# First block's feed-forward on a joined operand, its scaling moved to GpSimd, and a reordered final norm

### What does this kernel compute?

```python
def rms_norm(x, g):                      # both blocks
    return x * rsqrt(mean(x * x) + 1e-6) * g

def first_block(x, ...):                 # 256 tokens, width 1024
    ...                                  # dilated attention, convolution, gates
    h = rms_norm(x, norm_ffn_pre[layer])
    u = h @ w_up[layer].astype(h.dtype)                     # 1024 x 5632
    u = causal_depthwise_conv(u, ffn_conv_w[layer], ffn_conv_b[layer])   # 3 taps
    u_gate, u_val = jnp.split(u, 2, axis=-1)
    f = jax.nn.gelu(u_gate, approximate=True) * u_val
    y = f @ w_down[layer].astype(f.dtype)                   # 2816 x 1024
    x = x + rms_norm(y, norm_ffn_post[layer])
    return x

def second_block(x, ...):
    x = x + 0.5 * swiglu(rms_norm_2(x, ffn1_norm[l]), ...)  # silu(h @ w1) * (h @ w3) @ w2
    ...                                                     # RWKV-7 and forgetting attention
    x = x + 0.5 * swiglu(rms_norm_2(x, ffn2_norm[l]), ...)
    return rms_norm_2(x, final_norm)
```

### Which lines change?

In the first feed-forward, gates 1 to 10 and values 1 to 9 now go through the joined operand as in the other two; the first gate and value and the last value stay as they were (`narrow`). So GpSimd has a new `feed(0)` that scales in place, ScalarE copies the second half, and ScalarE's tap and VectorE's convolution wait for GpSimd. On VectorE the split of the next chunk stands between the evacuation and the convolution, and another between the product and its low part. The order of the calls for the other two feed-forwards is kept. In the final norm, VectorE scales the first token tile ahead of the last residual, and ScalarE scales its half of that tile inside the second tile's root. The diff, whole:

```diff
--- before.py
+++ after.py
@@ -326,11 +326,15 @@
 
         def low_count(k, side, i):
 
-            return 2 * (FPAIRS - 1) * (k - 1) + 2 * (i - 1) + side + 1
+            return 2 * (FPAIRS - 1) * k - (k > 0) + 2 * (i - 1) + side + 1
 
         def scaled_count(k, second, i):
 
-            return 2 * (FPAIRS - 1) * (k - 1) + 2 * (i - 1) + second + 1
+            return 2 * (FPAIRS - 1) * k - (k > 0) + 2 * (i - 1) + second + 1
+
+        def narrow(k, side, i):
+
+            return i == 0 or k == 0 and side == 1 and i == FPAIRS - 1
 
         token_gain = region(8192, D)
         out_t = region(6144, TT, D)
@@ -1425,11 +1429,19 @@
                     gate = u_t[:, 0].rearrange("p (m t) -> p m t", m=2)
                     g.tensor_tensor(gate, gate, over(rstd[:], 2), ALU.mult).then_inc(
                         S["scaled"], told.one("scaled"))
-                    pool.wait_ge(S["act_gate"], FPAIRS * k + i + 1)
-                    gate = act_t.rearrange("p (m t) -> p m t", m=2)
-                    g.tensor_tensor(gate, gate, over(rstd[:], 2), ALU.mult).then_inc(
+                    if narrow(k, 1, i):
+                        continue
+                    if k == 0:
+                        pool.wait_ge(S["val_read"], i + 1)
+                        second = u_t[:, 1]
+                    else:
+                        pool.wait_ge(S["act_gate"], FPAIRS * k + i + 1)
+                        second = act_t
+                    second = second.rearrange("p (m t) -> p m t", m=2)
+                    g.tensor_tensor(second, second, over(rstd[:], 2), ALU.mult).then_inc(
                         S["scaled"], told.one("scaled"))
 
+            feed(0)
             feed(1)
 
             def low_of(n):
@@ -1494,7 +1506,7 @@
                     act.wait_ge(S["sq_used"], 4 * state["norm"] + p - 3)
                 a.activation(sq[:, p, :], source, ACT.Square).then_inc(S["sq_ready"], told.one("sq_ready"))
 
-            def root_mean(t, halves, root, signal):
+            def root_mean(t, halves, root, signal, between=None):
 
 
                 half, mean, whole = (stat[:, c + t:c + t + 1] for c in (0, 2, 4))
@@ -1507,6 +1519,8 @@
                         a.activation(mean, half, ACT.Identity, bias=eps[:, 0:1], scale=1.0 / D).then_inc(
                             S["act_step"], told.one("act_step"))
                         act.wait_ge(S["act_step"], told.value("act_step"))
+                        if between:
+                            between()
                 a.activation(root, whole, ACT.Sqrt, bias=mean, scale=1.0 / D).then_inc(S[signal], told.one(signal))
 
             def tile_ready(last, t, h):
@@ -1601,7 +1615,7 @@
                             S[done], told.one(done))
 
                 def gate_part(i):
-                    if k == 0 or i == 0:
+                    if i == 0:
                         act.wait_ge(S["gate_read"], before + i + 1)
                     else:
                         act.wait_ge(S["scaled"], scaled_count(k, 0, i))
@@ -1610,13 +1624,17 @@
                     else:
                         a.activation(act_t, u_t[:, 0], ACT.Silu).then_inc(S["act_gate"], told.one("act_gate"))
 
-                def val_part(i):
-                    if k == 0:
+                def gelu(i):
+                    act.wait_ge(S["conv_gate"], 4 * (i + 1))
+                    a.activation(act_t, flat(acc[:, 0]), ACT.Gelu_apprx_tanh).then_inc(
+                        S["act_gate"], told.one("act_gate"))
+
+                def val_taps(i):
+                    if narrow(k, 1, i):
                         act.wait_ge(S["val_read"], before + i + 1)
-                        taps(1, i, "taps_val")
-                        act.wait_ge(S["conv_gate"], 4 * (i + 1))
-                        a.activation(act_t, flat(acc[:, 0]), ACT.Gelu_apprx_tanh).then_inc(
-                            S["act_gate"], told.one("act_gate"))
+                    else:
+                        act.wait_ge(S["scaled"], scaled_count(k, 1, i))
+                    taps(1, i, "taps_val")
 
                 def f_part(i):
                     act.wait_ge(S["f_ready"], before + i + 1)
@@ -1626,39 +1644,54 @@
                         S["f_hi"], told.one("f_hi"))
 
                 def low_sums(side, i):
-
-                    if k == 0:
-                        return
                     act.wait_ge(S["chunk_used"], b0 + 3 * i + side)
                     a.activation(low_t[:, side].rearrange("p (m t) -> p m t", m=2),
                                  side_banks[1 - side][:, :, T:2 * T], ACT.Copy).then_inc(
                         S["low_copied"], told.one("low_copied"))
 
+                if k == 0:
+                    gate_part(0)
+                    split(b0 + 3)
+                    val_taps(0)
+                    gelu(0)
+                    split(b0 + 4)
+                    f_part(0)
+                    for i in range(1, FPAIRS - 1):
+                        low_sums(0, i)
+                        split(b0 + 3 * i + 2)
+                        gate_part(i)
+                        low_sums(1, i)
+                        split(b0 + 3 * i + 3)
+                        gelu(i)
+                        val_taps(i)
+                        split(b0 + 3 * i + 4)
+                        f_part(i)
+                    low_sums(0, FPAIRS - 1)
+                    split(b0 + 32)
+                    gate_part(FPAIRS - 1)
+                    gelu(FPAIRS - 1)
+                    val_taps(FPAIRS - 1)
+                    split(b0 + 33)
+                    f_part(FPAIRS - 1)
+                    split(b0 + 34)
+                    return
+
                 gate_part(0)
                 split(b0 + 3)
-                val_part(0)
                 split(b0 + 4)
                 f_part(0)
                 low_sums(0, 1)
-                if k > 0:
-                    split(b0 + 5)
+                split(b0 + 5)
                 gate_part(1)
-                if k == 0:
-                    split(b0 + 5)
                 for i in range(1, FPAIRS - 1):
                     low_sums(1, i)
-                    val_part(i)
                     split(b0 + 3 * i + 3)
                     f_part(i)
                     split(b0 + 3 * i + 4)
                     low_sums(0, i + 1)
-                    if k > 0:
-                        split(b0 + 3 * i + 5)
+                    split(b0 + 3 * i + 5)
                     gate_part(i + 1)
-                    if k == 0:
-                        split(b0 + 3 * i + 5)
                 low_sums(1, FPAIRS - 1)
-                val_part(FPAIRS - 1)
                 split(b0 + 33)
                 f_part(FPAIRS - 1)
                 split(b0 + 34)
@@ -1786,14 +1819,17 @@
             feed(2)
 
             root_table()
+            def high_scaled(t):
+
+                act.wait_ge(S["token_rstd"], t + 1)
+                act.wait_ge(S["y_gained"], 8 + (2, 4)[t])
+                o = out_t[:, t, 512:1024]
+                a.activation(o, o, ACT.Copy, scale=stat[:, 8 + t:9 + t]).then_inc(S["out_high"], told.one("out_high"))
+
             for t in range(TT):
                 root_mean(t, [(x[:, t, 512 * h:512 * (h + 1)], "x_updated", 16 + 2 * t + h + 1) for h in range(2)],
-                          stat[:, 6 + t:7 + t], "post_root")
-            for t in range(TT):
-                act.wait_ge(S["token_rstd"], t + 1)
-                act.wait_ge(S["y_gained"], 8 + 2 * t + 2)
-                o = out_t[:, t, 512:1024]
-                a.activation(o, o, ACT.Copy, scale=stat[:, 8 + t:9 + t]).then_inc(S["out_high"], told.one("out_high"))
+                          stat[:, 6 + t:7 + t], "post_root", between=(lambda: high_scaled(0)) if t else None)
+            high_scaled(1)
 
 
         @block.vector
@@ -1937,9 +1973,9 @@
                     chunk = b0 + side if i == 0 else b0 + 3 * i - 1 + side
                     dve.wait_ge(S["chunk_used"], chunk + 1)
                     o = u_t[:, side].rearrange("p (m t) -> p m t", m=2)
-                    if k == 0 or i == 0:
+                    if narrow(k, side, i):
                         dve.wait_ge(S["rstd"], state["rstd"])
-                        v.tensor_tensor(o, pairs(2 * (i % 2) + side), over(rstd[:], 2), ALU.mult).then_inc(
+                        v.tensor_tensor(o, pairs(side if i == 0 else 0), over(rstd[:], 2), ALU.mult).then_inc(
                             S[name], told.one(name))
                     else:
                         dve.wait_ge(S["low_copied"], low_count(k, side, i))
@@ -1947,21 +1983,18 @@
                                         low_t[:, side].rearrange("p (m t) -> p m t", m=2), ALU.add).then_inc(
                             S[name], told.one(name))
 
-                def gate_part(i, low):
-                    evacuate(0, i, "gate_read")
-                    split(low)
-                    if k == 0:
-                        dve.wait_ge(S["gate_read"], told.value("gate_read"))
```

(129 more changed lines are left out.)

### What did one profiled run look like?

One profiled execution on the slowest core, in us unless ns is written; L12 is line 12 of the kernel. 1 busy time (PEld: TensorE's weight loads), 2 busy tenths in 40 slices (PEclk: granted clock), 3 DMA queues, 4 the chain that ended last, 5 costly groups with the idle time before them and its releaser, 6 DMA issues.

```text
span 1120.7 us, 20963 instructions
## 1 busy us (share of the span) xinstructions
PE 1108.9 (99%) x8970; PEld 1023.2 (91%) x8970; DVE 770.9 (69%) x1033; ACT 581.5 (52%) x711; POOL 277.3 (25%) x167
## 2 busy tenths in 40 slices
PE   9999999999999999999999999999999999999997
PEld 9999999999999999888888889999999989888886
DVE  4888978757787767776456467984368675564565
ACT  6433344594765545575445448623244656454454
POOL 3888784000000000003313330113030002233132
PEclk9999999999999999999999999999999999999999
DMA  8586553355456555545565564423134444655651
GB/s 271 192 278 212 188 188 113 113 185 185 145 194 207 187 187 187 187 130 190 194 200 183 191 193 153 145 78 115 40 116 149 149 155 152 220 178 194 211 172 52
DMA packets 147150, 190.00 MB, mean 170 GB/s; under 512 B 7659, under 2 KB 132139, under 8 KB 146943
## 3 DMA queue, kind: packets, MB, share of 16 engines
q1 hardware_dynamic: 145743, 184.32, 50.2%
q0 software_dynamic: 1264, 4.55, 1.2%
q10 hardware_dynamic: 64, 0.02, 0.0%
HBM read 187.79 MB, written 2.65 MB: 170 GB/s over the span
## 4 chain that ended last, share of the span: by engine, by line
PE 94%; DVE 3%; ACT 2%; issue 1%; ACTq 0%; DVEq 0%
PE banks L2253 14%; PE banks L2254 14%; PE banks L2255 14%; PE banks L2305 13%; PE banks L2310 7%; PE bank L2420 6%; PE bank L2421 6%; PE bank L2422 6%; PE bank L599 2%; PE bank L668 1%; DVE w_lo L1813 1%; PE bank L2528 1%; PE bank L2255 1%; PE bank L2254 1%; PE bank L2253 1%; PE banks L2421 1%
## 5 line engine op out<-in xcount | busy, mean ns | idle before, releaser
L1489 ACT ACTIVATE w_hi<-w_raw 128x2048 fp32r<-128x2048 f32 x170 | 324.1, 1909 | 84.7 <-PE banks L2255 60.9
L1813 DVE TENSOR_TENSOR w_lo<-w_raw,w_hi 128x2048 fp32r<-128x2048 f32 x144 | 334.7, 2328 | 42.1 <-ACT w_hi L1489 41.7
L2253 PE MATMUL banks<-X_both,w_hi 128*128 128x256 f32 x1120 | 321.3, 287 | 0.6 <-DVE w_lo L1813 0.5
L2254 PE MATMUL banks<-X_both,w_hi 128*128 128x256 f32 x1120 | 316.8, 283 | 0.0
L2255 PE MATMUL banks<-X_both,w_lo 128*128 128x256 f32 x1120 | 316.8, 283 | 0.0
L2253 PEld LDWEIGHTS banks<-X_both,w_hi 128*128 128x128 f32 x1120 | 214.5, 192 | 5.1 <-issue 2.6
L2254 PEld LDWEIGHTS banks<-X_both,w_hi 128*128 128x128 f32 x1120 | 214.6, 192 | 0.5
L2255 PEld LDWEIGHTS banks<-X_both,w_lo 128*128 128x128 f32 x1120 | 214.5, 192 | 0.0
L2305 PE MATMUL banks<-X_both,w_hi 128*128 128x512 f32 x640 | 201.0, 395 | 0.2 <-DVE w_lo L1813 0.2
L1426 POOL TENSOR_TENSOR arena<-arena,rstd 128x512 f32<-128x512 f32 x20 | 65.4, 3270 | 502.7 <-DVE arena L1946 502.7
L2310 PEld LDWEIGHTS banks<-X_both,w_lo 128*128 128x128 f32 x640 | 120.2, 188 | 28.2
(11 more groups left out here) (334 smaller groups left out, 1627.5 us busy)
## 6 DMA issues: line engine op xcount, KB each, us to landing
w_raw<-in_ffn_w_dram SPq DMA_DIRECT2D x66, 1024.0 KB, 5.2
w_raw<-in_w_in_dram SPq DMA_DIRECT2D x52, 1024.0 KB, 5.1
w_raw<-in_w_up_dram SPq DMA_DIRECT2D x22, 1024.0 KB, 5.1
w_raw<-in_w_down_dram SPq DMA_DIRECT2D x11, 1024.0 KB, 5.0
w_raw<-in_w_out_dram SPq DMA_DIRECT2D x8, 1024.0 KB, 4.9
w_raw<-in_conv_pw_w_dram SPq DMA_DIRECT2D x4, 1024.0 KB, 4.9
w_raw<-in_w_attn_out_dram SPq DMA_DIRECT2D x2, 1024.0 KB, 5.0
w_raw<-in_rwkv_proj_dram SPq DMA_DIRECT2D x2, 1024.0 KB, 4.8
```

The source lines that it names most:

```text
L1489: a.activation(w_hi[slot][:, :], raw[slot][:, :], ACT.Copy).then_inc(S["w_hi"], told.one("w_hi"))
L1813: v.tensor_tensor(w_lo[slot][:, :], raw[slot][:, :], w_hi[slot][:, :].bitcast(F32), ALU.subtract).then_inc(S["w_lo"], told.one("w_lo"))
L2253: pe.matmul(o, wh, xh, start=start, stop=False, skip_group_check=True)
L2254: pe.matmul(o, wh, xl, start=False, stop=False, skip_group_check=True)
```

### How long did it take before?

| what | value |
|---|---|
| time, median of 3 runs | 1122.13 us (1122.07 to 1122.37) |
| the profiled execution's own time | 1122.54 us |
| its span in the profile | 1120.7 us |
| TensorE (PE) busy | 1108.9 us, 99% of the span |
| VectorE (DVE) busy | 770.9 us, 69% |
| ScalarE (ACT) busy | 581.5 us, 52% |
| GpSimd (POOL) busy | 277.3 us, 25% |
| DMA | 190.00 MB, mean 170 GB/s |
| steady part of the first feed-forward, 296 to 461 us: PE / DVE / ACT / POOL busy | 164.76 / 124.40 / 92.22 / 0.00 us |
| steady part of the second, 491 to 652 us: PE / DVE / ACT / POOL busy | 160.72 / 90.67 / 81.63 / 41.09 us |

### What was expected?

VectorE's serial chain, 17.3 us a pair, was to bound the first feed-forward instead of TensorE. The sum 1122.1 + 6.7 - 0.7 gave about 1128; the forecast was 1127.6 us, range 1122.5 to 1131, with chance 0.76 of slower.

### Did it help?

Slower: a run takes 0.7% more time than it did.

The changed kernel takes 1129.9 us (median of 6 runs, 1129.48 to 1130.49) against 1122.1 us (6 runs): 7.8 us slower, ratio 1.007 with a 95% interval of 1.006 to 1.0081. Its span in the profile is 1128.0 us, 7.3 more.

The account below looks back on a forecast made before the run.

Parts of the forecast that it names:

- VectorE's chain through GpSimd's scaling: First feed-forward: convolution starts 2.5 us later, twice a pair, so VectorE's pair grows from 12.38 to 17.3 us.
- The forecast's own sum: Whole kernel: 1122.1 us before, plus 6.7 for the later last product chunk, minus 0.7 for the last norm, about 1128.
- the last norm: End of the kernel: the reordered norm gives back about 0.7 us, half of the final pair of scalings.
- The step from the second feed-forward to the first: GpSimd's scaling, 3.27 us in the second feed-forward, was taken for the first, ending 4.04 us after the evacuation began.
- The gain that was set against it: First feed-forward: the joined operand cuts TensorE's pair from 16.98 to 16.59 us, 0.39 a pair, at most about 3.8.
- The position of the last product chunk: End of the first feed-forward: last product chunk starts near 482.3 us against 475.57, 6.7 us later.
- The rival: First feed-forward: GpSimd precedes the split, scales well under 3.27 us, VectorE's chain falls below 16.6; about 1118 us; faster: 0.16.

### Why was the prediction right, and what its sum left out?

The forecast was 1127.6 us, slower, because VectorE's chain through GpSimd's scaling would take 17.3 us for a pair of the first feed-forward, more than TensorE's 17.0. The time was 1129.9 us, and the traces show this chain. The forecast's own sum, 1122.1 + 6.7 - 0.7, makes 1128.1 us; for the half microsecond less no reason was given.

That the time came so close is partly luck, since terms that were left out or mis-sized pulled both ways. The last product chunk of the stage came 0.26 us later than the sum had it, a lower clock of TensorE behind it cost 2.35 us that the sum did not have, and the last norm gave 0.7 us more than it counted. Stretches that the change does not touch gave 0.6 us. The last half microsecond is that the two profiled executions differ by 7.3 us and the medians by 7.8.

**The main cause.** VectorE takes evacuation, split, convolution, for gate and value, then product, split and low part in one strict order, and low part and next evacuation follow without a gap, so that every link adds to the period. The change puts GpSimd's scaling and then ScalarE's taps between evacuation and convolution. A split (VectorE's 2.28 us for the low part of a weight chunk) stands there to fill that time, but the scaling ended 4.04 us after the evacuation began, more than a microsecond after the split's end. Each convolution therefore waited 2.4 us that it had not waited before, twice a pair. VectorE's period was 17.30 us, against the 16.59 us that TensorE needs on the joined operand (one matmul with both parts of x) and the 16.98 us it had needed before. With the same scaling done by VectorE itself, everything else kept, the kernel took 1116.91 us, 5.2 us less than before the change; with GpSimd's scaling kept and the joined operand taken out again, 1129.34 us. So the chain through GpSimd is the cause, and the joined operand is not.

Most of the loss does not come pair by pair. The two periods differ by 0.32 us, 2.9 us over nine pairs, and up to the start of the tenth product chunk TensorE had lost only 1.25 us, counted from the stage's first evacuation (168.64 us against 167.39). What VectorE lost first is its lead: before, the low part for the second product chunk was ready at 324.89 us and used at 332.89, after, ready at 330.63 and used at 331.30. At the end of the stage nothing is left to cover VectorE's last pair of 12.69 us but one product chunk of 5.3 us, so that TensorE idles 6.82 us there and not 1.22.

**The step from the second feed-forward to the first** held. There the same scaling had been seen to take 3.27 us beside a split and 1.30 us without one, and it took 3.26 to 3.29 us at its new place, where it started 0.15 to 0.17 us after the split. The Trainium skill, page "SBUF — State Buffer", section "Who interferes with whom", says that a VectorE instruction with two inputs in SBUF contends with a GpSimd instruction that reads SBUF, that the port pair they share is an exclusive lock, and that the order of issue decides who blocks. The trace agrees: GpSimd began second, and finished 1.2 us after the split's end, about the 1.30 us that it needs alone. No run tried this stage with the scaling away from a split, so what the overlap costs the kernel is not shown.

**The gain that was set against it,** 0.39 us of TensorE's time a pair, was real: 16.59 us a pair was measured once VectorE did the scaling itself. That run's 5.2 us, less the 1.6 us that the last norm gives alone, leave 3.6, close to the 3.8 us that the forecast named as the most. With the scaling on GpSimd the gain showed only at the start: TensorE's second product chunk began 16.59 us after the first, the third 16.76 us later, and the next ones 17.3 us apart, as VectorE set the pace.

**The position of the last product chunk** was forecast 6.7 us later and came 6.96 us later, counted from the stage's first evacuation. It is the sum of VectorE's chain: 12.80 us to the second pair's evacuation (11.18 before, for a split now stands ahead of the first low part), nine pairs of 17.30, and 12.69 for the last pair. Of the 6.96 us, 1.62 lie ahead of the second pair, 2.49 in that pair (14.81 us before), 2.56 in the next eight together and 0.29 in the last.

**A term that the sum left out** is TensorE's clock. Of the delay of 6.96 us, 5.6 gathered in the single idle wait ahead of the last chunk, 6.82 us where it had been 1.22. After it the granted clock was 0.50, and the chunk took 7.71 us instead of 5.36. With 27 unused matmuls in that wait it took 5.35 us at a clock of 1.00, and the kernel 1127.97 us, 5.55 us slower than the kernel before and not 7.8. The forecast counted the delay that the wait stands for, but not what the wait does to the clock: 2.35 us, the largest term that its sum lacked. The Trainium skill, page "TensorE: Matmul & The Clock Gate", section "What's actually happening", says that activity releases the throttle and that the idle state is 1.2 GHz; the trace agrees, with 0.50 after the idle wait and 1.00 where it was filled.

**The last norm was mis-sized, and its reason was wrong.** It was put at 0.7 us, half of the final pair of scalings. Alone on the old kernel it gave 1.6 us (interval 0.4 to 2.5), and the two traces show 1.4. The shorter last scaling gave nothing: from the last addition to the end of the last scaling the kernel took 3.06 us before and 3.07 us with the new norm alone, since the scaling that was moved ahead now holds up ScalarE's last square by 0.30 us and the one that is left waits for VectorE's reciprocal. What the forecast missed is that the last addition also moves ahead: VectorE now adds the last tile 0.43 us after the last matmul began and not 1.55, since the product of the tile before with the norm's gain, 0.69 us, now comes behind it and VectorE's wait of 0.45 us for ScalarE's root is covered by the addition before. That is 1.1 us; the other 0.3 us lies behind the last scaling and is put down to no cause.

**The rival** that the forecast named, GpSimd getting in ahead of the split, did not come about in a single pair: ScalarE's high part was ready each time, so that the split began 0.15 to 0.17 us before the scaling.

The 0.89 us ahead of the stage, on code that was not changed, lie within what executions differ by: the stage's first evacuation began between 300.40 and 301.34 us in the seven traces, and at 300.60 us in the one with the new norm alone. The 0.30 us behind the stage are put down to no cause.

### What carries over to other kernels?

Work that is moved to an idle engine still stands in the chain of the engine that waits for it: add up the serial order of that engine, link by link, and compare the sum with the period of the engine that sets the pace, here 17.3 against 16.6 us, before counting busy time. A chain that falls behind can cost little while the other engine has work left and most at the end of the stage, here 5.6 of 7.0 us, so compute when its last link lands. Take the duration of the moved operation from a place where the same neighbour runs beside it (3.27 us), not from where it runs alone (1.30 us). When a delay gathers into one wait of microseconds on TensorE, look at the granted clock behind it, too: here 6.8 us of idling cost 2.35 more.

### What was not expected of the hardware?

A matmul of 128 columns with plain float32 operands, used as a filler, appears as two matmul records and takes 0.222 us, while a matmul on rounded operands with 256 columns follows its neighbour after 0.120 us. And idle time ahead of TensorE's instructions understates a wait. In the run with separate operands and the scaling on GpSimd, TensorE's product chunks began 16.98 us apart at first and 17.2 to 17.3 us apart in the last four ahead of the eleventh, once it had to wait for VectorE's 17.28 us. In those four the chunk's first matmul began 0.23 to 0.31 us after the one ahead of it, where it had been 0.12, and the next one 0.33 us later, where it had been 0.23. Yet the waits show only the 6.8 us at the end, since the modelled end of a matmul (0.28 us long with 256 columns, 0.39 with 512) covers all or nearly all of such a gap.
